# The steps of attention heads, turns and state space groups gathered into fewer visits of TensorE

### What is the reference?

```python
for l in range(2):                                        # first block
    h = rms_norm(x) * norm_g[l]
    q_a, k_a, v_a, z_a, c_q, c_kv, k_r, z_b = split(h @ w_in[l])
    # differential heads: two score maps of 256 x 256, weights p0 - lam * p1
    o_a = rms_norm((softmax(s0 + bias) - lam * softmax(s1 + bias)) @ v_a) * subln_g * (1 - lambda_init)
    o_a = o_a * silu(z_a)
    q_nope, q_rope = split(rms_norm(c_q) @ w_uq[l]); k_nope, v_b = split(rms_norm(c_kv) @ w_ukv[l])
    # latent heads: scores of 128 plain and 64 rotated dimensions
    o_b = (softmax((q_nope @ k_nope.T + rope(q_rope) @ rope(k_r).T) * scale) @ v_b) * silu(z_b)
    x = x + concat(o_a, o_b) @ w_out[l]
x = rms_norm(x) * final_norm_g
# second block
z, xbc, dt, q, k, v = split(rms_norm(x) @ w_in_2)
xs, B, C = split(silu(causal_conv4(xbc)))                 # 8 groups of 4 heads of 64
y_ssm = rms_norm((ssd_scan(xs, softplus(dt), a, B, C) + d_skip * xs) * silu(z)) * ssm_norm_w
y_att = merge of three dilated window attentions of q, k, v (16 heads of 128)
x = x + rms_norm(concat(y_ssm, y_att) @ w_out_2)
x = x + rms_norm(relu(rms_norm(x) @ w_up) ** 2 @ w_down)
```

### What does the change do?

The four steps of a head get slots that are two apart, and the steps of neighbouring heads fall into the same slot. A differential head's turn of the weights goes from slot 4h to 4h-1, where the turn of the output of the head before already stands. Latent heads and dilated heads each have one visit in every two slots; the latent heads begin four slots earlier and the last output turn falls in the first slot of the next product. Two turns of the attention output, and two of the scan's input, share a slot. In the scan the decays keep a slot of their own (ScalarE and VectorE), and TensorE's score, apply and turn share slots four apart, except the last turn. Within a visit of TensorE the order becomes output turn, apply, turn of weights, score. On VectorE the differential weights move in front of the slot's split, ahead of `diff_finish`, and the dilated head's reciprocal moves from the finishing slot to the turn's slot. Waits for values and keys name the unit that holds the head's half or quarter.

```diff
@@ -141,25 +141,24 @@
 
 SLOT = offsets(("kr", 2), ("zb", 2 * UC), ("uq_rope", 2), ("nope", 8), ("vb", 4), ("o_diff", 16), ("o_mla", 16))
 
-DIFF_AT = [(4 * h - 3, 4 * h, 4 * h + 1, 4 * h + 3) for h in range(DH)]
-MLA_AT = [(32 + s, 34 + s, 35 + s, 36 + s) for s in (0, 1, 3, 4, 7, 8, 10, 11)]
+DIFF_AT = [(4 * h - 3, 4 * h - 1, 4 * h + 1, 4 * h + 3) for h in range(DH)]
+MLA_AT = [(28 + 2 * h, 30 + 2 * h, 32 + 2 * h, 34 + 2 * h) for h in range(MH)]
 
 
 KR_AT, LATENT_AT, ROPE_K_AT, ROPE_Q_AT = 7, (11, 15), 19, 23
 
 GATE_B_AT = (26, 27)
 
-DIL_AT = [(2 * h - 2, 2 * h, 2 * h + 1) for h in range(AH)]
-
-ATT_AT = (9, 10, 11, 12, 57, 58, 59, 60)
-XS_AT = [UC * (i // 2 + 1) + 5 + i % 2 for i in range(8)]
+DIL_AT = [(2 * h - 4, 2 * h - 2, 2 * h) for h in range(AH)]
+
+ATT_AT = (9, 9, 11, 11, 57, 57, 59, 59)
+XS_AT = [UC * (i // 2 + 1) + 6 for i in range(8)]
 SUMS_AT = 18
 
 TAPS_AT = [UC * (i + 1) + j for i in range(8) for j in ((1, 2, 3, 6) if i == 7 else (0, 1, 2, 3))]
 SILU_AT = [UC * (i + 1) + j for i in range(8) for j in ((8,) if i == 7 else (2, 4))]
 
-SCAN_AT = [(-3, 2, 7), (1, 6, 11), (5, 10, 15), (9, 14, 19), (12, 17, 25), (16, 21, 27), (20, 25, 30),
-           (24, 29, 34)]
+SCAN_AT = [(4 * g - 3, 4 * g - 2, 4 * g + 2, min(4 * g + 10, 28 + g)) for g in range(SG)]
 
 
 def head_no(kind, l, h):
...
@@ -704,14 +703,12 @@
                     ins.then_inc(rope_q_turned, 1)
 
                 def layer_slot(slot):
-                    for h, (_, turn_at, _, _) in enumerate(DIFF_AT):
-                        if slot == turn_at:
-                            pe.wait_ge(weighed, 8 * l + h + 1)
-                            p_turn(head_no("diff", l, h), w_s)
-                    for h, (_, turn_at, _, _) in enumerate(MLA_AT):
-                        if slot == turn_at:
-                            pe.wait_ge(exped, head_no("mla", l, h) + 1)
-                            p_turn(head_no("mla", l, h), sc[h % 2][:, 0, :])
+                    for h, (_, _, _, move_at) in enumerate(DIFF_AT):
+                        if slot == move_at:
+                            out_turn(head_no("diff", l, h), diff_ot)
+                    for h, (_, _, _, move_at) in enumerate(MLA_AT):
+                        if slot == move_at:
+                            out_turn(head_no("mla", l, h), mla_ot)
                     for h, (_, _, apply_at, _) in enumerate(DIFF_AT):
                         if slot == apply_at:
                             if h == 0:
@@ -722,17 +719,20 @@
                             apply(head_no("diff", l, h), lambda t: tok[:, t, h * DV:(h + 1) * DV])
                     for h, (_, _, apply_at, _) in enumerate(MLA_AT):
                         if slot == apply_at:
+                            if h % 4 == 0:
+                                pe.wait_ge(evac_a, OUT_A["vb", l, h // 4])
+                                pe.wait_ge(evac_v, OUT_V["vb", l, h // 4])
                             if h == 0:
-                                pe.wait_ge(evac_a, OUT_A["vb", l, 1])
-                                pe.wait_ge(evac_v, OUT_V["vb", l, 1])
                                 pe.wait_ge(moved_lo, head_no("diff", l, 7) + 1)
                             apply(head_no("mla", l, h), lambda t: tok[:, t, h * MV:(h + 1) * MV])
-                    for h, (_, _, _, move_at) in enumerate(DIFF_AT):
-                        if slot == move_at:
-                            out_turn(head_no("diff", l, h), diff_ot)
-                    for h, (_, _, _, move_at) in enumerate(MLA_AT):
-                        if slot == move_at:
-                            out_turn(head_no("mla", l, h), mla_ot)
+                    for h, (_, turn_at, _, _) in enumerate(DIFF_AT):
+                        if slot == turn_at:
+                            pe.wait_ge(weighed, 8 * l + h + 1)
+                            p_turn(head_no("diff", l, h), w_s)
+                    for h, (_, turn_at, _, _) in enumerate(MLA_AT):
+                        if slot == turn_at:
+                            pe.wait_ge(exped, head_no("mla", l, h) + 1)
+                            p_turn(head_no("mla", l, h), sc[h % 2][:, 0, :])
                     for h, (score_at, _, _, _) in enumerate(DIFF_AT):
                         if slot == score_at:
                             if h == 3:
@@ -747,9 +747,9 @@
                             diff_score(h)
                     for h, (score_at, _, _, _) in enumerate(MLA_AT):
                         if slot == score_at:
-                            if h == 0:
-                                pe.wait_ge(evac_a, OUT_A["nope", l, 3])
-                                pe.wait_ge(evac_v, OUT_V["nope", l, 3])
+                            if h % 4 == 0:
+                                pe.wait_ge(evac_a, OUT_A["nope", l, 2 + h // 4])
+                                pe.wait_ge(evac_v, OUT_V["nope", l, 2 + h // 4])
                             mla_score(h)
                     if slot == KR_AT:
                         kr_turn()
@@ -844,9 +844,9 @@
                         pe.wait_ge(exped, g + 1)
                         p_turn(g, sc2[h % 2][:, 0, :])
                     if slot == apply_at:
-                        if h == 0:
-                            pe.wait_ge(evac_a, OUT_A["v2", 3])
-                            pe.wait_ge(evac_v, OUT_V["v2", 3])
+                        if h % 4 == 0:
+                            pe.wait_ge(evac_a, OUT_A["v2", h // 4])
+                            pe.wait_ge(evac_v, OUT_V["v2", h // 4])
                         apply(g, lambda t: v2t[:, t, h * AD:(h + 1) * AD])
 
             for i in range(3):
@@ -893,16 +893,17 @@
             def conv_slot(slot):
                 if slot == 0:
                     dt_turn()
-                if slot in ATT_AT:
-                    kp = ATT_AT.index(slot)
-                    if kp == 1:
-
-                        pe.wait_ge(dt_ready, 1)
-                    if kp == 5:
-                        pe.wait_ge(dt_sums_out, 1)
-                    turn("att", kp, att_tiles, 2 + kp % 2, 2)
-                if slot in XS_AT:
-                    turn_x(XS_AT.index(slot))
+                for kp, at in enumerate(ATT_AT):
+                    if slot == at:
+                        if kp == 1:
+
+                            pe.wait_ge(dt_ready, 1)
+                        if kp == 5:
+                            pe.wait_ge(dt_sums_out, 1)
+                        turn("att", kp, att_tiles, 2 + kp % 2, 2)
+                for i, at in enumerate(XS_AT):
+                    if slot == at:
+                        turn_x(i)
                 if slot == SUMS_AT:
                     dt_sums()
 
...
@@ -936,7 +937,7 @@
                 ins.then_inc(scan_y, 1)
 
             def scan_slot(slot):
-                for g, (score_at, apply_at, turn_at) in enumerate(SCAN_AT):
+                for g, (_, score_at, apply_at, turn_at) in enumerate(SCAN_AT):
                     if slot == turn_at:
                         pe.wait_ge(scan_out, g + 1)
                         if g == 0:
@@ -1291,6 +1292,7 @@
                 phase, col = (("x", 1), g_col) if l == 0 else ("pre", pre_col)
 
                 def o_mla_hook(i, j):
+                    layer_slot(SLOT["o_mla"] + 4 * i + j)
                     if i and j in (1, 2):
                         kp = 2 * (i - 1) + j - 1
                         if kp == 0 and l == 0:
...
@@ -1388,7 +1390,7 @@
                                                      rows[:, r, t * P:(t + 1) * P], ACT.Relu,
                                                      bias=acs[:, blk, h:h + 1], scale=-1.0)
                         ins.then_inc(decayed, 1)
-                    if slot == score_at + 2:
+                    if slot == decay_at + 2:
                         act.wait_ge(decayed, 2 * g + 2)
                         act.activation(decs[g % 2], decs[g % 2], ACT.Exp, scale=-1.0).then_inc(scan_exp, 1)
 
...
@@ -1735,6 +1737,20 @@
                     step(dve.tensor_tensor(d3, s3, bcast(cs), ALU.mult))
                     return dve.tensor_tensor(d3, d3, rot, ALU.add)
 
+                def diff_weights(h):
+
+                    reciprocal_step(head_no("diff", l, h), 0, 2)
+                    *_, rec = head_stats(0, 2)
+                    dve.tensor_scalar(rec[:, 2:4], rec[:, 2:4], stat[:, 62:63], None, ALU.mult)
+                    for t, (lo, hi, _) in enumerate(ROWS):
+                        ins = dve.tensor_scalar(sc[0][:, 0, lo:hi], sc[0][:, 0, lo:hi], rec[:, t:t + 1], None,
+                                                ALU.mult)
+                    step(ins)
+                    for t, (lo, hi, _) in enumerate(ROWS):
+                        ins = dve.scalar_tensor_tensor(w_s[:, lo:hi], sc[0][:, 1, lo:hi], rec[:, 2 + t:3 + t],
+                                                       sc[0][:, 0, lo:hi], ALU.mult, ALU.add)
+                    ins.then_inc(weighed, 1)
+
                 def diff_finish(h):
 
                     g = head_no("diff", l, h)
```

(45 more changed lines are left out.)

### Where does the old version spend its time?

The page is one execution under the profiler, slowest core; times in us unless marked ns, Lnnn a source line. Parts: engine busy times, 40 slices in busy tenths (PEclk is TensorE's granted clock), DMA queues, the critical chain, the costliest instruction groups (busy, mean ns, idle before and its releaser), DMA issues.

```text
span 2416.9 us, 32723 instructions
## 1 busy us (share of the span) xinstructions
PE 2398.2 (99%) x13114; PEld 2066.3 (85%) x13114; DVE 1519.3 (63%) x2237; ACT 1168.8 (48%) x1722; POOL 69.9 (3%) x93
## 2 busy tenths in 40 slices
PE   9999999999999999999999999999999999999997
PEld 8888888888888888888889999888888888888886
DVE  6555776655567576554556778665765665666657
ACT  5445564544456554444444446754544444444443
POOL 0000000000000000000000002410000000000000
PEclk9999999999999999999999999999999999999999
DMA  8666544566655456666555655555565565555653
GB/s 290 192 195 179 154 153 139 177 189 192 194 152 151 140 183 189 187 190 193 165 145 157 184 175 183 183 179 196 166 200 192 187 196 190 191 192 186 195 191 136
DMA packets 254291, 436.69 MB, mean 181 GB/s; under 512 B 28323, under 2 KB 53411, under 8 KB 253628
## 3 DMA queue, kind: packets, MB, share of 16 engines
q1 hardware_dynamic: 249744, 420.34, 56.0%
q0 software_dynamic: 2288, 10.94, 1.3%
q10 hardware_dynamic: 2108, 3.32, 0.4%
HBM read 432.40 MB, written 4.24 MB: 181 GB/s over the span
## 4 chain that ended last, share of the span: by engine, by line
PE 97%; DVE 2%; ACT 1%; issue 0%; DMA 0%; POOL 0%; SPq 0%; ACTq 0%; DVEq 0%
PE ps L496 20%; PE ps L518 17%; PE ps L520 17%; PE ps L522 17%; PE ps L500 10%; PE ps L473 3%; PE ps L475 3%; PE ps L474 3%; PE ps L552 1%; PE ps L575 1%; PE ps L664 0%; PE ps L665 0%; PE ps L583 0%; PE ps L584 0%; PE ps L585 0%
## 5 line engine op out<-in xcount | busy, mean ns | idle before, releaser
L1506 DVE TENSOR_TENSOR w_lo<-raw,w_hi 128x1024 fp32r<-128x1024 f32 (+1 forms) x801 | 977.8, 1223 | 824.1 <-ACT w_hi L1022 823.4
L1022 ACT CAST w_hi<-raw 128x1024 fp32r<-128x1024 f32 (+1 forms) x801 | 835.6, 1046 | 1030.2 <-PE ps L522 510.5
L496 PE MATMUL ps<-a,w_hi 128*128 128x512 f32 x2048 | 645.2, 396 | 2.4 <-DVE a L1561 2.2
L518 PE MATMUL ps<-w_hi,a 128*128 128x512 f32 x1840 | 583.0, 398 | 0.0
L520 PE MATMUL ps<-w_lo,a 128*128 128x512 f32 x1840 | 568.5, 390 | 0.0
L522 PE MATMUL ps<-w_hi,a 128*128 128x512 f32 x1840 | 567.5, 390 | 0.0
L500 PEld LDWEIGHTS ps<-a,w_lo 128*128 128x128 f32 x2048 | 384.7, 188 | 90.8
L522 PEld LDWEIGHTS ps<-w_hi,a 128*128 128x128 f32 x1840 | 345.4, 188 | 74.0
L520 PEld LDWEIGHTS ps<-w_lo,a 128*128 128x128 f32 x1840 | 345.3, 188 | 73.6
L500 PE MATMUL ps<-a,w_lo 128*128 128x256 f32 x2048 | 402.5, 278 | 0.0
L518 PEld LDWEIGHTS ps<-w_hi,a 128*128 128x128 f32 x1840 | 336.6, 188 | 66.2 <-issue 4.0
(11 more groups left out here) (219 smaller groups left out, 1418.7 us busy)
## 6 DMA issues: line engine op xcount, KB each, us to landing
raw<-in_w_in SPq DMA_DIRECT2D x384, 512.0 KB
raw<-in_w_out SPq DMA_DIRECT2D x128, 512.0 KB
raw<-in_w_up SPq DMA_DIRECT2D x128, 512.0 KB
raw<-in_w_down SPq DMA_DIRECT2D x128, 512.0 KB
raw<-in_w_ukv SPq DMA_DIRECT2D x32, 256.0 KB
raw<-in_w_uq SPq DMA_DIRECT2D x24, 256.0 KB
arena<-sums_scratch POOLq DMA_DIRECT2D x16, 256.0 KB, 4.1
arena<-in_rows_c POOLq DMA_DIRECT2D x3, 1024.0 KB, 6.5
```

The lines of the kernel that those rows point to most:

```text
L496: pe.matmul(bank(key, f), wh, a[:, tiles[k], :, :].rearrange("p i s -> p (i s)"), start=k == 0, stop=False, skip_group_check=True)
L518: pe.matmul(bank(key, t), a[:, tiles[k], 0, tokens[t]], wh, start=k == 0, stop=False)
L1022: act.copy(w_hi[:, s, 0:size[c]], raw[:, s, 0:size[c]]).then_inc(rounded, 1)
L1506: dve.tensor_tensor(w_lo[:, s, 0:size[c]], raw[:, s, 0:size[c]], w_hi[:, s, 0:size[c]].bitcast(F32), ALU.subtract).then_inc(split, 1)
```

### How fast was the old version?

| what | value |
|---|---|
| time, median of three | 2419.37 us |
| the profiled execution's own time | 2418.4 us |
| its span | 2416.9 us |
| granted TensorE clock, mean | 0.998 |
| TensorE busy (matmul) | 2398.2 us, 99% of the span |
| VectorE busy | 1519.3 us, 63% |
| ScalarE busy | 1168.8 us, 48% |
| share of TensorE in the chain that ended last | 97% |

### Faster or slower?

Run time went up by 0.76%.

The changed kernel took 2436.86 us (median of four executions, 2436.78 to 2438.45) against 2418.83 us before: 18.0 us slower, a ratio of 1.0076 with a 95% interval of 1.0064 to 1.0088. The forecast was 2428 us, range 2419 to 2436.

The account below looks back on a forecast made before the run. The prediction took TensorE, busy 99% of the span, to bound the kernel. It summed 6.7 us (dilated) + 3.5 (differential) - 1.2 (saved visits) = 9.0 us, single waits of 1 us each way cancelling: 2428 us, range 2419 to 2436.

Parts of the forecast that it names:

- Nothing but waits and the price of a visit: Whole kernel: only what a visit itself costs TensorE, and new waits in front of it, can move the time.
- The dilated heads: 0.45 us late, 15 times, 6.7 us: Dilated heads: apply comes 0.99 us sooner, finishing step is 0.34 late, about 0.45 with handover and weight load; 6.7 us lost.
- The differential heads: 0.25 us late, 14 times, 3.5 us: Differential heads: `diff_finish` behind the weights is ready at 305.8, output turn comes at 305.7; 3.5 us lost over 14 turns.
- A merged visit saves 0.02 us: TensorE, all merged visits: some 62 visits saved at 0.02 us each, about 1.2 us gained in all.
- Single waits cost 1 us and a few of before go, 1 us: First latent apply and last scan turn: new waits may cost 1 us; a few earlier waits vanish, gaining 1 us.
- The strongest way to the other side: Whole kernel: short handovers and early VectorE mean no new wait; merged visits and lost waits leave 2417 us; no separate chance.

### Why the prediction had the direction right and the size wrong

**Main cause.** The change made the kernel 18.0 us slower because TensorE reaches steps of the dilated and the differential heads before VectorE, which works in program order, has done what they need. With the dilated finishing step (VectorE's scaling of a head's output, which frees its bank) moved ahead of its slot's split and the differential turn and weights put back, all other merged visits kept, the kernel took 2419.61 us, where it took 2436.86 with neither and 2418.39 before the change. What VectorE does, it does in the order of its program: the weights of a differential head whose exponentials had ended at 247.26 us started at 249.37, right behind the split of a late chunk. The Trainium skill, page "TensorE: Matmul & The Clock Gate", section "Architectural detail: the array is 16× 32×32, not 1× 128×128", says that VectorE is a strict queue, first in, first out. The trace agrees.

**Nothing but waits and the price of a visit could move the time.** Right in the waits. TensorE was busy for 99% of the span, no matmul was removed, and nearly all of the loss is waits for VectorE and what follows them. But what follows them was left out: a fall of TensorE's clock, told below, which is neither a wait nor the price of a visit.

**The dilated heads: 0.45 us late, 15 times, 6.7 us.** Right in its mechanism, a little small. The finishing step was tied to the end of the chunk before through a round and a split, and with the middle visit gone TensorE was there 0.49 us too early; the stage lost 8.25 us. With the finishing step put ahead of the split, that stage was 0.80 us faster than before the change, with the same merged visits.

**The differential heads: 0.25 us late, 14 times, 3.5 us.** This is the step that failed: the term was sized from one ordinary head, in which VectorE is free when the exponentials end. The heads lost 10.1 us in the profiled execution, 5.06 in the first layer and 5.04 in the second. The ordinary heads were even cheaper than forecast, 0.1 to 0.2 us each. What was missed is what else stands in VectorE's program just ahead of the weights. Behind the narrow unit (the small product for the rotated keys), whose last chunk is rounded late, the output turn waited 2.04 us (0.47 before), and behind the rotation of the queries 1.47 (none before), in each layer: 3.2 us of added waits by layer, from start to start. Of the 10.1 us, by the starts, the four long waits cost 5.8 net of what the merging saves, the falls of the clock behind two of them 3.2, and the ordinary heads 1.1. Before the change the weights, 1.6 us of work, stood behind the finishing step and their turn came a slot later, so they held up neither turn. With the turn and the weights put back to their old slot the loss was 0.04 and -0.01 us.

**The clock was not in the sum at all.** Behind the wait of 2.04 us, in both layers of the profiled execution, the granted clock fell to its lower level (1.2 instead of 2.4 GHz) for about three microseconds: 0.66 in the mean of 701 to 706 us, and in the second layer pairs of matmuls took 0.86 us instead of 0.46. A layer with the same waits and no fall lost 3.42 us, a layer with one 5.04: 1.6 us for a fall. The Trainium skill, page "TensorE: Matmul & The Clock Gate", section "Terms", has the lower setting as half-rate. The trace agrees nearly: 0.86 against 0.46 is 1.9 times.

**An alternative reading of the differential heads was that the finishing step, put behind the weights, held up the output turn.** The forecast's arithmetic hung on that order. With the two steps exchanged the kernel took 2433.5 us: the wait moved from the output turn to the turn of the weights in the same visit (1.14 us, four times), and 2.41 us by layer stayed. So at these places the weights come too late for a turn two slots after the score, whichever step stands first; the order itself was worth 3.4 us of the kernel's time.

**A merged visit saves 0.02 us.** About right where it can be read: a dilated head's two chunks and its steps took 7.12 us with one visit and no wait, 7.15 with two. At that price 62 merged visits win a microsecond or two of 2419.

**Single waits cost 1 us and a few of before go, 1 us.** The first half was low: the latent heads lost 0.5 us in each layer, where the first apply waits 0.37 us (the profile names no releaser; the program holds it for the last differential output), and the scan 0.9. The second half did not come: of the waits of before in the changed steps, the 0.6 us of the scan stayed, and the two of 0.47 us at the differential output turns grew to 2.04.

The time, 2436.86 us, lay 0.9 us above the upper end of the range, 2436. The strongest way to the other side, that VectorE would be early enough for no new wait to arise, did not come.

### What carries over to other kernels?

When the engine that sets the pace is never idle, gathering small steps into fewer visits wins only what a visit costs beside its work, here 0.03 us, so read that first from the starts around one visit. Then check each shortened distance against the slowest instance of the step, not the usual one: look in the other engine's program at what stands between the input's arrival and the step (a late chunk, a rotation, an eviction), because an in-order engine serves that first. A step that frees a buffer belongs ahead of the streaming work of its slot: moving the dilated one there took 8.9 us off the changed kernel.

### What did the runs show of the hardware that was not expected?

A wait of about 2 us could be followed by a fall of TensorE's granted clock to its lower level, but was not each time: of four such waits (2.04 us, two each in the profiles of the changed kernel and of the one with the early dilated finishing step), three were followed by a fall and one was not. The waits of 1.47 us in the changed kernel were not followed by one (granted clock 1.00 from 326 to 332 us and from 775 to 782), nor were those of 1.14 us in the same place as the long ones, with the finishing step put ahead of the weights. Why the fourth wait was spared stays open. A fall cost about 1.6 us, nearly as much as the wait itself.
